# A gated recurrent network in three blocks: norm roots, first weight tiles, and the mlstm and ssd stages rearranged

**Trace summary.** How to read it: one execution, slowest core, us unless ns; L and a number is a source line. 1 busy time by engine, 2 the same in 40 slices (tenths; PEclk the granted TensorE clock), 3 DMA queues, 4 the chain that set the end, 5 groups by cost and what they waited for, 6 DMA issues and landing times. The chain is left out here.

```text
span 4479.8 us, 63470 instructions
## 1 busy us (share of the span) xinstructions
PE 4174.4 (93%) x26296; PEld 3308.6 (74%) x26296; DVE 2268.6 (51%) x2281; ACT 1166.4 (26%) x1380; POOL 1051.1 (23%) x552
## 2 busy tenths in 40 slices
PE   7999898899999999998899999999999899997789
PEld 5888776678787878877667768787878666675667
DVE  6444666452323231599965453425252545458853
ACT  3333342111111111222120122213131333336422
POOL 2222223132222222100022232323132111113231
PEclk8999998989999999999999989999999999998889
DMA  3111223221212121213233121112020212218441
GB/s 121 57 61 58 99 83 139 62 86 49 69 45 69 45 69 45 78 57 105 70 141 122 66 71 38 64 40 69 33 71 33 97 63 73 71 64 282 151 190 59
DMA packets 115634, 365.38 MB, mean 82 GB/s; under 512 B 12916, under 2 KB 14596, under 8 KB 115272
## 3 DMA queue, kind: packets, MB, share of 16 engines
q1 hardware_dynamic: 83104, 296.76, 19.5%
q10 hardware_dynamic: 32296, 65.11, 3.9%
HBM read 267.23 MB, written 94.58 MB: 81 GB/s over the span
## 5 line engine op out<-in xcount | busy, mean ns | idle before, releaser
L405 POOL CAST b_w_hi<-b_w 128x1024 fp32r<-128x1024 f32 x246 | 277.4, 1128 | 3124.4 <-PE ps L485 2316.0
L485 PE MATMUL ps<-b_hi,b_w_hi 128*128 128x512 f32 x1920 | 777.4, 405 | 70.0 <-DVE b_w_lo L420 17.7
L485 PE MATMUL ps<-b_lo,b_w_hi 128*128 128x512 f32 x1920 | 756.7, 394 | 0.0
L485 PE MATMUL ps<-b_hi,b_w_lo 128*128 128x512 f32 x1920 | 756.0, 394 | 0.0
L407 POOL TENSOR_TENSOR b_w_lo<-b_w,b_w_hi 128x1024 fp32r<-128x1024 f32 x246 | 631.6, 2568 | 19.7
L485 PE MATMUL ps<-h_hT_hi,b_w_hi 128*128 128x512 f32 x1216 | 509.6, 419 | 21.2 <-ACTq L511 9.8
L485 PEld LDWEIGHTS ps<-b_hi,b_w_hi 128*128 128x128 f32 x1920 | 365.6, 190 | 170.9 <-issue 61.4
L485 PE MATMUL ps<-h_hT_hi,b_w_lo 128*128 128x512 f32 x1216 | 479.1, 394 | 0.0
L485 PE MATMUL ps<-h_hT_lo,b_w_hi 128*128 128x512 f32 x1216 | 478.5, 394 | 0.0
L485 PEld LDWEIGHTS ps<-b_lo,b_w_hi 128*128 128x128 f32 x1920 | 366.1, 191 | 81.2 <-issue 8.4
L485 PEld LDWEIGHTS ps<-b_hi,b_w_lo 128*128 128x128 f32 x1920 | 365.9, 191 | 77.8
(11 more groups left out here) (657 smaller groups left out, 6188.3 us busy)
## 6 DMA issues: line engine op xcount, KB each, us to landing
b_w<-in_w SPq DMA_DIRECT2D x277, 512.0 KB, 3.5
scratch_x_park<-xT SPq DMA_DIRECT2D x24, 512.0 KB, 4.5
xT<-scratch_x_park SPq DMA_DIRECT2D x16, 512.0 KB, 6.4
scratch_gate_park<-ret_fill_out ACTq DMA_DIRECT2D x32, 256.0 KB, 2.1
scratch_o_park<-ret_o ACTq DMA_DIRECT2D x16, 512.0 KB, 4.3
scratch_gate_park<-rw_fill_out ACTq DMA_DIRECT2D x32, 256.0 KB, 2.0
scratch_sb_park<-rw_fill_out ACTq DMA_DIRECT2D x32, 256.0 KB, 2.0
scratch_xz_park<-sb_fill_out ACTq DMA_DIRECT2D x32, 256.0 KB, 2.0
```

What stands on the lines that cost most here:

```text
L405: pool.tensor_copy(hi, w).then_inc(self.rounded, 1)
L485: ins = pe.matmul(out[:, t], w, y, start=start, stop=stop)
```

**Starting point.**

| what | value |
|---|---|
| median of two runs | 4481.97 us |
| the profiled execution's own time | 4481.57 us |
| its span in the trace | 4479.8 us |
| TensorE matmuls busy | 4174.4 us, 93% |
| VectorE busy | 2268.6 us, 51% |
| ScalarE busy | 1166.4 us, 26% |
| GpSimd busy | 1051.1 us, 23% |
| mean granted TensorE clock | 0.959 of full speed |

**Reference program.**

```python
def _gated_head_norm(o, z, w):              # hgrn2 (hg), gla and mlstm branches of block 1
    bsz, nh, seq, dv = o.shape
    of = o.transpose(0, 2, 1, 3)
    of = of * lax.rsqrt(jnp.mean(of * of, axis=-1, keepdims=True) + NORM_EPS)
    of = of.reshape(bsz, seq, nh * dv) * w.astype(jnp.float32)
    return (of * jax.nn.silu(z.astype(jnp.float32))).astype(z.dtype)
...
def ssd_mixer(...):                          # block 3, 16 heads of 64, 2 groups, state 64
    xbc = jax.nn.silu(causal_depthwise_conv(xbc_raw, conv_w, conv_b))
    ...
    x_dt = xs * dt[..., None]
    cb = jnp.einsum('bclgn,bcsgn->bcgls', cm, bm)
    y_diag = jnp.einsum('bcgls,bcgjls,bcsgjp->bclgjp', cb, decay_in, x_dt)
    decay_states = jnp.exp(a_cs[..., -1:] - a_cs)
    states = jnp.einsum('bclgn,bcgjl,bclgjp->bcgjpn', bm, decay_states, x_dt)
    ...
    y_off = jnp.einsum('bclgn,bcgjpn,bcgjl->bclgjp', cm, prev_states, jnp.exp(a_cs))
    y = y_diag + y_off + xs * d_skip.reshape(g, j)[:, :, None]
...
def rwkv7_mixer(...):                        # block 3
    ...
    y = ((y - mean) * lax.rsqrt(var + GN_EPS)).reshape(b, s, RW_WIDTH) * ln_g + ln_b
...
x = x + y @ w_out                            # end of each block, then a root mean square norm
```

**Patch.** In the hg, gla and rwkv norms the reciprocal root is made on ScalarE as exp(-0.5 ln(v + eps)); before, ScalarE took the root and VectorE the reciprocal. The first weight tile of a projection is multiplied with the feature tiles outside and the two token halves inside, where the whole tile is done in one go. In the mlstm stage VectorE makes the rests of the activation tiles, one weight load moves ahead of a wait, part of the fill moves behind the last small product, and two additions move. In the ssd stage GpSimd has nothing left: VectorE makes the rests and the sum of squares, ScalarE rounds the weight tiles. The two heads of a unit lie on the two halves of the partitions for decays and state, so that one instruction does both; the decayed input is made straight from x with a product of two columns formed once. The diff, cut (gla and rwkv norms as hg's; multiply_part as multiply; OTHER_BANKS is a list of head and chunk pairs that the kernel already has):

```diff
 
-    def passes(self, s, halves, nk=KD, part=0):
+    def passes(self, s, halves, nk=KD, part=0, arriving=False):
 
         y_hi, y_lo = halves
-        for half in range(2):
+        order = [(half, k) for half in range(2) for k in range(nk)]
+        for half, k in sorted(order, key=lambda at: at[1]) if arriving else order:
             t = slice(half * 512, half * 512 + 512)
-            for k in range(nk):
-                wk = slice((part * nk + k) * P, (part * nk + k) * P + P)
-                hi, lo = self.w_hi[:, s, wk], self.w_lo[:, s, wk]
-                yield half, k, t, hi, y_hi[:, k, t], k == 0, False
-                yield half, k, t, hi, y_lo[:, k, t], False, False
-                yield half, k, t, lo, y_hi[:, k, t], False, k == nk - 1
+            wk = slice((part * nk + k) * P, (part * nk + k) * P + P)
+            hi, lo = self.w_hi[:, s, wk], self.w_lo[:, s, wk]
+            yield half, k, t, hi, y_hi[:, k, t], k == 0, False
+            yield half, k, t, hi, y_lo[:, k, t], False, False
+            yield half, k, t, lo, y_hi[:, k, t], False, k == nk - 1
 
     def multiply_part(self, pe, out, k, part, halves, y_cut=None):
 
         nk = KD // 2
...
+        arriving = y_cut is not None and (begin, end) == (0, 48)
+        for n, (half, ky, t, w, y, start, stop) in enumerate(
+                self.passes(k % self.RING, halves or (self.y_hi, self.y_lo), arriving=arriving)):
...
-                act.activation(ks[:, 0, :], B, ACT.Sqrt, bias=core.const(NORM_EPS)).then_inc(S["rooted"], 1)
+                act.activation(ks[:, 0, :], B, ACT.Ln, bias=core.const(NORM_EPS)).then_inc(S["logged"], 1)
+                act.wait_ge(S["logged"], u + 1)
+                act.activation(ks[:, 0, :], ks[:, 0, :], ACT.Exp, scale=-0.5).then_inc(S["rooted"], 1)
...
-                step(dve.reciprocal(ks[:, 0, :], ks[:, 0, :]))
                 step(dve.scalar_tensor_tensor(ks[:, 0, :], A[0], core.col_at("hg_nw", u), ks[:, 0, :], ALU.mult, ALU.mult))
...
-    PARTS = [12, 12, 10, 8, 8, 14]
+    PARTS = [12, 12, 10, 8, 8, 6, 8]
...
+                    stream.load(sp, base + stream.RING + tiles - 1)
                     sp.wait_ge(S["spread_done"], u * nsub)
...
-            for n in range(tiles - 1, KD):
+            for n in range(tiles, KD):
                 stream.load(sp, base + stream.RING + n)
 
         @block.gpsimd
         def _(pool):
-            for k in range(KD):
-                pool.wait_ge(S["y_rounded"], k + 1)
-                pool.tensor_tensor(stream.y_lo[:, k, :], y[:, k, :], stream.y_hi[:, k, :], ALU.subtract).then_inc(S["y_cut"], 1)
             for n in range(KD):
                 stream.cut_tile(pool, base + stream.RING - 1 + n)
...
+                fill(u, 6)
...
+            for e in range(KD):
+                dve.wait_ge(S["y_rounded"], e + 1)
+                dve.tensor_tensor(stream.y_lo[:, e, :], y[:, e, :], stream.y_hi[:, e, :], ALU.subtract).then_inc(S["y_cut"], 1)
...
                     dve.wait_ge(S["columns_kept"], 1)
+                add(u, 0)
...
-                add(u, 0)
                 add(u, 1)
...
                 dve.tensor_tensor(ms, B[:, M0:2 * M0], den, ALU.add).then_inc(S["powered"], 1)
-                add(u, 6)
                 dve.wait_ge(S["rooted"], u + 1)
...
                 ins.then_inc(S["unit_free"], 1)
+                add(u, 6)
                 add(u, 7)
...
+            act.wait_ge(conv_done, 1)
+            act.activation(bt[:, :], bt[:, :], ACT.Silu, bias=core.col("ssd_cb", KD)).then_inc(activated, 1)
+            act.wait_ge(conv_done, 2)
+            bias = core.col("ssd_cb", KD + 1)
+            for g, r in enumerate(groups):
+                ins = act.activation(ct[r, g, :], ct_raw[r, :], ACT.Silu, bias=bias[r, :])
+            ins.then_inc(activated, 1)
+            for g, r in enumerate(groups):
+                act.activation(ct[groups[1 - g], g, :], ct_raw[r, :], ACT.Silu, bias=bias[r, :])
...
-            dve.tensor_copy(cols[:, :], pair(core, 3)[:, 0:3 * NCH * H])
+            step(dve.tensor_copy(cols[:, :], pair(core, 3)[:, 0:3 * NCH * H]))
+            dt_cols, de_cols = (cols[:, n * NCH * H:(n + 1) * NCH * H] for n in (1, 2))
+            dve.tensor_tensor(de_cols, de_cols, dt_cols, ALU.mult)
...
-        @block.gpsimd
-        def _(pool):
-            for u in range(units):
-                if u % 4 == 0:
-                    for k in range(3):
-                        if u:
-                            pool.wait_ge(y_rounded, k + 1)
-                        pool.tensor_tensor(y_lo[:, k, :], raw[u // 4][:, k, :], y_hi[:, k, :], ALU.subtract).then_inc(y_cut, 1)
-                stream.cut_tile(pool, base + stream.RING - 1 + u)
-                for e in squares(u):
-                    if e:
-                        pool.wait_ge(squared, e + 1)
-                        if e >= 2:
-                            pool.wait_ge(summed, e - 1)
-                        pool.tensor_tensor(acc, acc, sq[:, e % 2, :], ALU.add).then_inc(summed, 1)
...
                 for c in range(NCH - 1):
-                    ins = pe.matmul(U[g_rows(u), c * P:c * P + P], btok[:, c, g * 64:g * 64 + 64], xend[:, c, :],
-                                    start=True, stop=True)
+                    for h in heads:
+                        ins = pe.matmul(U[h, c * 64:c * 64 + 64], btok[:, c, g * 64:g * 64 + 64], xend[:, c, h],
+                                        start=True, stop=True)
...
-                for c in range(1, NCH):
-                    s = slice(c * C, c * C + C)
-                    for sub, h in enumerate(heads):
-                        ins = pe.matmul(A[h, s], state[r, c, h], cdec[r, sub, s], start=False, stop=True,
-                                        skip_group_check=True)
+                for sub, c in OTHER_BANKS:
+                    s, h = slice(c * C, c * C + C), heads[sub]
+                    ins = pe.matmul(A[h, s], state[h, c, :], cdec[h, s], start=False, stop=True, skip_group_check=True)
...
-                first = 0 if u == 0 else 16
+                first = 0 if u % 4 == 0 else 16
...
+                stream.round_tile(act, base + stream.RING - 1 + u)
...
-            def spread(u, n, sub, width):
-                return colv[:, n, :, u * 2 + sub:u * 2 + sub + 1].to_broadcast([P, NCH, width])
+            def by_head(ap):
+                return ap.rearrange("p c (s d) -> p c s d", s=2)
+
+            def spread(u, n):
+                return colv[:, n, :, u * 2:u * 2 + 2].unsqueeze(3).to_broadcast([P, NCH, 2, 64])
 
             def take_x(u):
                 dve.wait_ge(x_turned, u + 1)
-                for sub, h in enumerate(heads):
-                    ins = dve.tensor_tensor(xdt[:, :, h], chunks(X)[:, :, h], spread(u, 1, sub, 64), ALU.mult)
-                step(ins)
-                for sub, h in enumerate(heads):
-                    ins = dve.tensor_tensor(xend[:, :, h], xdt[:, :, h], spread(u, 2, sub, 64), ALU.mult)
-                ins.then_inc(x_ready, 1)
+                dve.tensor_tensor(by_head(xend[:, :, :]), by_head(chunks(X)), spread(u, 2), ALU.mult).then_inc(x_ready, 1)
+                dve.tensor_tensor(by_head(xdt[:, :, :]), by_head(chunks(X)), spread(u, 1), ALU.mult)
 
             def take_out(u):
                 x = xs[:, u % 2, :]
                 dve.scalar_tensor_tensor(x, x, core.col("d_skip", u), A, ALU.mult, ALU.add).then_inc(out_free, 1)
 
             def advance_state(u):
-                r = g_rows(u)
                 dve.wait_ge(e_loaded, u * 32 + 32)
-                for sub in range(2):
-                    dve.tensor_tensor(cdec[r, sub, :], ct[r, :], erep[r, sub, :], ALU.mult)
+                dve.tensor_tensor(cdec[:, :], ct[:, u // 4, :], erep[:, :], ALU.mult)
                 dve.wait_ge(update_done, u + 1)
-                step(dve.tensor_copy(state[r, 1, :], U[r, 0:P]))
+                step(dve.tensor_copy(state[:, 1, :], U[:, 0:64]))
                 for c in range(1, NCH - 1):
-                    for sub, h in enumerate(heads):
-                        ins = dve.scalar_tensor_tensor(state[r, c + 1, h], state[r, c, h],
-                                                       erep[r, sub, c * C + C - 1:c * C + C],
-                                                       U[r, c * P + sub * 64:c * P + sub * 64 + 64], ALU.mult, ALU.add)
+                    ins = dve.scalar_tensor_tensor(state[:, c + 1, :], state[:, c, :], erep[:, c * C + C - 1:c * C + C],
+                                                   U[:, c * 64:c * 64 + 64], ALU.mult, ALU.add)
...
+            def cut_branch(b):
+                for k in range(4):
+                    if b:
+                        dve.wait_ge(y_rounded, k + 1)
+                    dve.tensor_tensor(y_lo[:, k, :], raw[b][:, k, :], y_hi[:, k, :], ALU.subtract).then_inc(y_cut, 1)
+
+            def add_squares(u):
+                for e in squares(u):
+                    if e:
+                        dve.wait_ge(squared, e + 1)
```

(94 more changed lines are left out.)

**Outcome.** The edit saved 1.7% of the run time.

The kernel after takes 4406.72 us (median of 4406.54 and 4406.90), against 4481.97 us: 75 us less, a ratio of 0.983 with a 95% interval of 0.981 to 0.985. The forecast was 4424 us with a range of 4396 to 4448.

A forecast was written before the change was run, and what follows sets the result against it. It took TensorE's work plus its gaps as the bound, so changes count only where TensorE waits or runs at a low clock. Terms 20 - 3 + 22 + 10 + 9, about 58 us off 4482, gave 4424 us, range 4396 to 4448.

The forecast's parts named there:

- First weight tiles: Feature tiles outside give each arriving tile six matmuls instead of three: 9 us gained over some nine first tiles.
- The mlstm stage: Activation rests on VectorE, undisturbed convolution, earlier weight load, earlier addition and a higher clock: 22 us gained.
- The ssd stages: VectorE sets the ssd pace; it and the stage lose some 20 us, less 3 us in the gate stage.
- 13 + 18 + 10 - 26: VectorE in ssd: decayed C 13, fewer state steps and scaled inputs 18, convolution 10; added rests and sums cost 26 us.
- others falling a little: Ssd stage: with GpSimd silent, VectorE instructions besides the convolution get a little shorter too; no size given.
- The 3 us of loss in the gate stage: Ssd gate stage: longer preparation of C there costs 3 us.
- The roots: Reciprocals of 6.55 us hidden behind fill except at the ends of rwkv and gla: 5 us gained at each.
- The way to a slower kernel: Ssd stage: new subtractions ahead of TensorE's operands expose 26 us, interleaved halves delay first evacuations: about 4492 us.

**Why the prediction was right, and where it was not.**

The time fell by 75 us, to 4406.7 us, within the forecast range of 4396 to 4448, but 17 us under the likeliest time of 4424. The main cause of the outcome is that TensorE waits less, in places where its waits went with a low clock: of the 75.0 us by which the span of the trace is shorter, 45 us are idle time of TensorE and 30 us are busy time. Undone one by one from the full change, the new order in first weight tiles cost 35 us, the mlstm stage 31 us and the ssd stage with its gates 15 us. That is 81 us for a change of 75. The new root in the gla norm works against them: with the old one put back the trace is 6.5 us shorter. And the kernels were timed in separate rounds, in which the kernel before itself moved between 4478.1 and 4482.2 us, so each of these numbers is good to some 4 us by estimate.

- **First weight tiles, forecast 9 us, measured 34.** This is the step that was most wrong. The mechanism was right, that each arriving feature tile now feeds six matmuls instead of three and hides the next one's preparation. The forecast counted one us for each of some nine such tiles and named no clock there. With the old order put back alone the kernel took 4441.5 us, with the new order alone in the kernel before 4448.7 against 4482.2 us, so 35 and 34 us. Of the 38.1 us by which the spans of the traces differ, 13.3 us are idle time and 24.8 us are busy time of the same 26408 matmuls: after short waits, looked at in one such tile, their starts lay 0.43 us apart instead of 0.23, at a granted clock of 0.51, which is 1.2 instead of 2.4 GHz, for some 6 us beyond the last wait. The Trainium skill, in "TensorE: Matmul & The Clock Gate", under "Loop structure matters more than you think", says that the loop nest decides whether matmuls stay warm; these two runs agree, with 24 to 25 us of busy time for nothing but the order of two loops.

- **The mlstm stage, forecast 22 us, measured 25.5 in the trace and 31 with the stage put back.** Right in kind, too small in size. TensorE's waits for the activation rests made by GpSimd (8.8 us) and for the weight rest (9.1 us) went, as said; in all the stage lost 19 us of TensorE's idle time and 7 us of its busy time, the clock going from 0.87 to 0.93. With GpSimd making only the activation rests again the kernel took 4417.9 us, 11 us more, 8 of them in the stage, since the waits returned and the convolution took 2.8 to 3.3 us a step beside GpSimd instead of 1.29. How the other 17 us are shared among the earlier weight load and the moved additions and fill is open. The forecast did not count the wait at the stage's end, where the next projection now waits 3.5 us instead of 6.2 for its input.

- **The ssd stages, forecast 20 less 3 us, measured 15.** The step taken was that VectorE sets the pace and the stage loses what VectorE loses. VectorE went from 188 to 157 us busy, 31 us less instead of the 20 forecast; the terms that the forecast put in numbers come to 15 us (13 + 18 + 10 - 26), the other 5 being what it called others falling a little, and of those the gate products and masks alone gave 9 us (27.4 to 21.3 and 21.8 to 18.8). But the stage got only half of the 31: TensorE's waits for ScalarE stayed at 24 us (23.5 before), and VectorE itself now stands idle for ScalarE's evacuations for 23.6 us instead of 3.6. So VectorE did not set the pace alone, and that the sum came near is in part luck: too small a relief was counted in full. The stage's 15 us are 9 us of TensorE's idle time and 6 us of its busy time. With both stages put back the kernel took 4421.3 us; which part of the rearrangement gives the gain was not tried. The 3 us of loss in the gate stage did not show (0.3 us in the stretch that holds it).

- **The roots, forecast 10 us, in the traces about nothing: 4 to 5 gained and 6 lost.** At the end of rwkv the forecast 5 us came: the wait of TensorE fell from 9.8 to 5.6 us, and the stretch was 5.5 us shorter than before, and still 4.4 us shorter with the old order of first tiles put back; the root there was not tried alone. At the end of gla the sign was wrong. The step taken was that the last reciprocal of 6.55 us delayed the stage's end. It did not: TensorE's projection matmuls there ended 0.6 us before it, and TensorE then waited for a load of the mlstm rows, 5.8 us before and 5.6 with the reciprocal gone. The way to the next mean product became longer instead, by a second table load of 1.28 us and an exponential of 1.06 us. TensorE waited 1.9 us in each of the two units and then ran its four products in 3.6 us instead of 1.9 in the first of them. With square root and reciprocal put back in gla alone the mlstm stage began 6.1 us sooner; that kernel's time, 4400.0 us, is too close to 4406.7 us across separate rounds to prove it alone. The Trainium skill, in "ScalarE: Activation LUTs", under "Table sets: the hidden batching unit", says that a logarithm followed by an exponential needs one table load, as one set has both; here the trace shows a load of 1283 ns ahead of each, and the measurement decides.

- **The way to a slower kernel**, VectorE's new subtractions in the ssd stage standing in front of TensorE's operands, did not come: TensorE's waits for activation rests there went from 8.7 to 7.8 us. The 4492 us named for it follow from no row.

So the total lies within the range partly by luck. With the first tiles and the mlstm stage at what they measured and the rest as forecast the sum would be 4424 - 25 - 3.5, about 4395.5 us, just below the range, and lower still with the 31 us of the run; the roots, which gave nothing of their 10 us, and the ssd stage, 2 us short, brought it back.

**What to carry to other kernels.**

A short periodic wait of TensorE costs more than its idle time: count also how long the matmuls behind it run at twice their spacing, and look for a loop order in which each arriving operand feeds more work. Where one engine sets the pace of a stage, ask which engine comes next before taking the whole of its relief as gain. Before moving a reciprocal off VectorE, check whether it stands in front of anything, and whether the replacement lengthens the path that releases a buffer.

**What the hardware showed that was not expected.**

- After three short waits, of 1.0, 2.2 and 1.8 us with three matmuls between one and the next, TensorE ran at 1.2 instead of 2.4 GHz for some 6 us (granted clock 0.51), and a reorder of two loops took 24 us off the busy time of 26296 unchanged matmuls.
- A VectorE step with two inputs in SBUF took up to 3253 ns in the mean of three beside GpSimd's subtractions, against 1285 ns undisturbed: 2.5 times as long.
- A logarithm and an exponential back to back loaded a table each (1283 ns).
